# Narrow gate and router products with the small weight stationary

## The edit

The narrow products are made the other way round. Each pair of weight parts lies side by side (high columns, then low ones, for each chunk of `narrow_r`), and this is now the stationary operand, read as a window of 128 columns of which the first 16 or 32 matter; the rest is the next chunk's or zero. The 256 tokens stream, first `xh` and then `xl`, one pair of matmuls for each of the eight chunks, each pair waiting for its own chunk of `xl`: 16 matmuls in place of 48. All four products of parts are made. The result lies in bank 4 with weight columns on the partitions. DVE copies its 16 or 32 rows to `rows2` (`thin_out`), and PE turns it back and adds the high and the low rows with four f32 matmuls against parts of the identity (`narrow_sums`). At the first two calls these stand in the middle of the slab behind (`between`), at the router directly behind `narrow`. At the first call the copy stands behind the cut of unit 0, at the second and third in front of the cut that follows `turned`.

`narrow_r` is zeroed by GpSimd at the start, and ACT waits for the constants before it writes there. To make room, the slot numbers `iot` move into the shared `area` and are written behind the root of the last block's norm, with a semaphore `slots` for DVE.

The diff, cut to its core:

```diff
--- before.py
+++ after.py
@@ -65,7 +65,6 @@
         upp = sb("upp", [P, 7, P], U8)
-        iot = sb("iot", [P, CAP])
         mhalf = sb("mhalf", [P, 16])
@@ -74,10 +73,10 @@
-        narrow_r = sb("narrow_r", [P, 2 * DC * 2 * GD_H], F32R)
+        narrow_r = sb("narrow_r", [P, 2 * DC * 2 * GD_H + 96], F32R)
         def narrow_parts(n):
-            return narrow_r[:, 0:2 * DC * n].rearrange("p (a c n) -> p a c n", a=2, c=DC)
+            return narrow_r[:, 0:2 * DC * n].rearrange("p (c a n) -> p a c n", a=2, c=DC)
@@ -130,7 +129,7 @@
         osq = view(12352, 2048, "p (g d) -> p g d", g=16)
-        rows2 = sb("rows2", [GD_H, 2, S])
+        rows2 = sb("rows2", [4 * GD_H, 2, S])
         sqb = xn[:, :, :].rearrange("p b (h t) -> p b h t", h=4)
@@ -142,6 +141,7 @@
         eyg = view(4864, D)
+        iot = view(5888, CAP)
         fgain = view(6144, D)
@@ -166,6 +166,7 @@
         masks = sem("masks")
+        slots = sem("slots")
         pack_t = sem("pack_t")
@@ -178,6 +179,7 @@
         small_hi, small_lo = sem("small_hi"), sem("small_lo")
+        thin_pe, thin_ev = sem("thin_pe"), sem("thin_ev")
         ev0, ev0v = sem("ev0"), sem("ev0v")
@@ -381,10 +383,9 @@
             own(pool.memset(mhalf[:, :], -0.5))
+            own(pool.memset(narrow_r[:, :].bitcast(F32), 0.0))
             own(pool.iota(xorI[:, 0, :], pattern=[[1, P]], base=0, channel_multiplier=0))
             own(pool.iota(xorI[:, 1, :], pattern=[[0, P]], base=0, channel_multiplier=1))
-            own(pool.iota(iot[:, :], pattern=[[1, CAP]], base=0, channel_multiplier=0,
-                          allow_small_or_imprecise_dtypes=True))
             settled()
@@ -412,6 +413,8 @@
             roots(5, TC, 1)
+            pool.iota(iot, pattern=[[1, CAP]], base=0, channel_multiplier=0,
+                      allow_small_or_imprecise_dtypes=True).then_inc(slots, 1)
             roots(6, TC, 1)
@@ -452,6 +455,7 @@
             act.wait_ge(par_in, 16 * N_PAR)
+            act.wait_ge(consts, 1)
             small_high(w_if, w_if_r)
@@ -746,18 +750,25 @@
+            def thin_out(m, n):
+
+                dve.wait_ge(thin_pe, m)
+                dve.tensor_copy(rows2[0:2 * n, 0, :], bank[4][0:2 * n, 0:S]).then_inc(thin_ev, 1)
+
             small_low(1, w_if, w_if_r)
...
             turned(0, gcol(0))
+            cuts.to(0)
+            thin_out(1, 2 * ML_H)
             cuts.to(CUT - 1)
...
             dve.wait_ge(par_in, 16 * N_PAR)
-            dve.tensor_tensor(G, bank[4][:, 0:16].rearrange("p (c n) -> p c n", c=TC),
+            dve.tensor_tensor(G, bank[4][:, S:S + 16].rearrange("p (c n) -> p c n", c=TC),
                               bif[:, :].unsqueeze(1).to_broadcast([P, TC, 8]), ALU.add).then_inc(g0_dve, 1)
@@ -898,11 +909,12 @@
             turned(3, gcol(3))
+            thin_out(2, 2 * GD_H)
             cuts.to(2 * GDN0 - 1 + CUT)
...
             dve.wait_ge(g1_pe, 1)
-            bk = bank[4][:, 0:32].rearrange("p (c n) -> p c n", c=TC)
+            bk = bank[4][:, S:S + 32].rearrange("p (c n) -> p c n", c=TC)
             own(dve.tensor_copy(SB[:, :, 0:8], bk[:, :, 0:8]))
@@ -1059,6 +1071,7 @@
             turned(5, gcol(4))
+            thin_out(3, NE)
             cuts.to(MU0 + AHEAD - 1)
@@ -1075,7 +1088,9 @@
             dve.wait_ge(r_pe, 1)
-            step(dve.tensor_copy(t8(0), bank[4][:, 0:16].rearrange(r16, c=TC)))
+            step(dve.tensor_copy(t8(0), bank[4][:, S:S + 16].rearrange(r16, c=TC)))
+
+            dve.wait_ge(slots, 1)
@@ -1236,7 +1251,7 @@
-            def tall(k, at, fresh=None):
+            def tall(k, at, fresh=None, between=None):
@@ -1251,6 +1266,8 @@
                         ins.then_inc(unit_used, 1)
+                    if c == 3 and between is not None:
+                        between()
@@ -1270,13 +1287,23 @@
-            def narrow(wr, n):
-
+            def narrow(i, n):
+
+                for c in range(DC):
+                    fresh_part(i, c)
+                    both = narrow_r[:, 2 * n * c:2 * n * c + P]
+                    mm(bank[4][:, 0:S], both, xh[:, c, :], start=(c == 0), stop=False, skip_group_check=True)
+                    ins = mm(bank[4][:, 0:S], both, xl[:, c, :], start=False, stop=(c == DC - 1),
+                             skip_group_check=True)
+                ins.then_inc(thin_pe, 1)
+
+            def narrow_sums(m, n):
+
+                pe.wait_ge(thin_ev, m)
                 for t in range(TC):
-                    v = slice(t * P, (t + 1) * P)
-                    for c in range(DC):
-                        ins = three(bank[4][:, n * t:n * (t + 1)], xh[:, c, v], xl[:, c, v], wr[:, 0, c, :],
-                                    wr[:, 1, c, :], start=(c == 0), stop=(c == DC - 1))
+                    o, parts = bank[4][:, S + n * t:S + n * (t + 1)], rows2[0:2 * n, 0, t * P:(t + 1) * P]
+                    mm(o, parts, ident[0:2 * n, 0:n], start=True, stop=False)
+                    ins = mm(o, parts, ident[0:2 * n, n:2 * n], start=False, stop=True)
                 return ins
@@ -1288,10 +1315,9 @@
             pe.wait_ge(pack_e, 1)
-            pe.wait_ge(hT_lo[0], DC)
             pe.wait_ge(small_lo, 1)
-            narrow(w_if_r, 2 * ML_H).then_inc(g0_pe, 1)
-            tall(0, 6)
+            narrow(0, 2 * ML_H)
+            tall(0, 6, between=lambda: narrow_sums(1, 2 * ML_H).then_inc(g0_pe, 1))
@@ -1403,16 +1429,18 @@
             pe.wait_ge(res[1], 4)
-            pe.wait_ge(hT_lo[3], DC)
             pe.wait_ge(small_lo, 2)
-            narrow(w_ba_r, 2 * GD_H).then_inc(g1_pe, 1)
-
-            def gdn_in(s):
+            narrow(3, 2 * GD_H)
+
+            def gdn_in(s, between=None):
                 at = 2 * ((s + 3) % 4)
...
                     pe.wait_ge(ssq_ev, 2 * (s - 3))
-                (tall if s < 6 else flat)(GDN0 + s, at)
+                if s < 6:
+                    tall(GDN0 + s, at, between=between)
+                else:
+                    flat(GDN0 + s, at)
@@ -1424,7 +1452,7 @@
-            gdn_in(0)
+            gdn_in(0, lambda: narrow_sums(2, 2 * GD_H).then_inc(g1_pe, 1))
@@ -1537,9 +1565,9 @@
             pe.wait_ge(res[2], 4)
-            pe.wait_ge(hT_lo[5], DC)
             pe.wait_ge(small_lo, 3)
-            narrow(w_rt_r, NE).then_inc(r_pe, 1)
+            narrow(5, NE)
+            narrow_sums(3, NE).then_inc(r_pe, 1)
             pe.wait_ge(r_dve, 2)
...
             mm(bank[5][:, 0:8], incl[:, :], sel[:, 0:8], start=True, stop=True)
```

## What the kernel has to compute

```python
x += mlstm(rms_norm(x))     # chunkwise linear attention with input and forget gates, 4 heads
x += swiglu(rms_norm(x))    # 3584 hidden columns
x += gdn(rms_norm(x))       # gated delta net: conv on q/k/v, beta and decay per head, 8 heads
x += moe(rms_norm(x))       # top 2 of 8 experts, 3584 hidden columns each
out = rms_norm(x)
```

```python
p = (h @ w_in).astype(f32)            # mLSTM: last 8 columns are the gates i, f of 4 heads
gates = (gates + b_if).transpose(0, 2, 1)
log_i, log_f = gates[:, :4], log_sigmoid(gates[:, 4:])

p = h @ w_in                          # GDN: last 16 columns are b and a of 8 heads
beta = sigmoid(b_raw)
g = -(exp(a_log) * softplus(a_raw + dt_bias))

logits = t @ router                   # MoE: 8 columns, one for each expert
top_v, top_i = top_k(logits, 2)
top_w = softmax(top_v)
```

## The kernel as it stood

| | us |
|---|---|
| median of 3 runs | 1766.14 |
| lowest and highest of them | 1765.75, 1771.73 |
| span of the profiled execution | 1769.8 |
| PE, DVE, ACT busy in it | 1674.5, 1250.4, 1007.6 |

### Its profile

How to read it: one execution, slowest core, us unless ns; L and a number is a source line. 1 busy time by engine, 2 the same in 40 slices (tenths; PEclk the granted TensorE clock), 3 DMA queues, 4 the chain that set the end, 5 groups by cost and what they waited for, 6 DMA issues and landing times.

```text
span 1769.8 us, 22626 instructions
## 1 busy us (share of the span) xinstructions
PE 1674.5 (95%) x8742; PEld 1304.4 (74%) x8742; DVE 1250.4 (71%) x1103; ACT 1007.6 (57%) x837; POOL 16.6 (1%) x36
## 2 busy tenths in 40 slices
PE   7999999998989977999999999999999999999996
PEld 6868999988876976676666666676776776776764
DVE  3544545553974554688787887887887887887886
ACT  4444343434472223576776776776775776776774
POOL 0000000000000010000000000000000000000000
PEclk9989999997999987999999999999999999999998
DMA  8523555552441003599899899898997997998993
GB/s 284 174 94 121 189 190 191 184 174 80 139 140 70 1 1 107 205 363 345 311 355 349 302 365 346 310 362 324 345 371 282 361 366 290 366 362 299 370 359 117
DMA packets 192469, 440.84 MB, mean 249 GB/s; under 512 B 10393, under 2 KB 10530, under 8 KB 192418
## 3 DMA queue, kind: packets, MB, share of 16 engines
q1 hardware_dynamic: 192274, 439.59, 69.4%
q10 hardware_dynamic: 144, 0.52, 0.1%
HBM read 439.04 MB, written 1.05 MB: 249 GB/s over the span
## 4 chain that ended last, share of the span: by engine, by line
PE 88%; DVE 6%; ACT 3%; issue 2%; POOL 1%; SPq 0%; DMA 0%; DVEq 0%; ACTq 0%; POOLq 0%
PE bank L1206 25%; PE bank L1208 25%; PE bank L1207 25%; PE bank L1560 2%; DVE wlo L259 2%; ACT whi L254 2%; PE bank L1636 1%; PE bank L1507 1%; PE bank L1496 1%; PE bank L1506 1%; PE bank L1573 1%; DVE area L954 1%; PE bank L1213 1%; POOL rs L404 1%; PE bank L1514 1%
## 5 line engine op out<-in xcount | busy, mean ns | idle before, releaser
L259 DVE TENSOR_TENSOR wlo<-raw,whi 128x2048 fp32r<-128x2048 f32 x417 | 947.7, 2289 | 293.9 <-ACT whi L254 292.5
L254 ACT ACTIVATE whi<-raw 128x2048 fp32r<-128x2048 f32 x417 | 796.2, 1916 | 345.1 <-PE bank L1208 345.1
L1206 PE MATMUL bank<-whi,hTr 128*96 128x512 f32 (+1 forms) x1056 | 423.0, 401 | 1.5 <-DVE hTr L1139 1.1
L1208 PE MATMUL bank<-whi,hTr 128*96 128x512 f32 (+1 forms) x1056 | 416.8, 395 | 0.0
L1207 PE MATMUL bank<-wlo,hTr 128*96 128x512 f32 (+1 forms) x1056 | 414.6, 393 | 0.0
L1206 PE MATMUL bank<-whi,hr 128*96 128x512 f32 (+1 forms) x560 | 225.5, 403 | 19.0 <-DVE hr L1152 17.5
L1206 PEld LDWEIGHTS bank<-whi,hTr 128*96 128x96 f32 (+1 forms) x1056 | 175.2, 166 | 69.8 <-issue 2.2
L1208 PEld LDWEIGHTS bank<-whi,hTr 128*96 128x96 f32 (+1 forms) x1056 | 174.8, 166 | 69.8
L1207 PEld LDWEIGHTS bank<-wlo,hTr 128*96 128x96 f32 (+1 forms) x1056 | 175.6, 166 | 67.3 <-issue 2.1
L1208 PE MATMUL bank<-whi,hr 128*96 128x512 f32 (+1 forms) x560 | 224.2, 400 | 0.0
L1207 PE MATMUL bank<-wlo,hr 128*96 128x512 f32 (+1 forms) x560 | 222.9, 398 | 0.0
(11 more groups left out here) (261 smaller groups left out, 1158.7 us busy)
## 6 DMA issues: line engine op xcount, KB each, us to landing
raw<-in_l_moe_w_gate SPq DMA_DIRECT2D x114, 1024.0 KB, 5.6
raw<-in_l_moe_w_up SPq DMA_DIRECT2D x113, 1024.0 KB, 6.5
raw<-in_l_moe_w_down SPq DMA_DIRECT2D x112, 1024.0 KB, 6.3
raw<-in_l_gdn_w_in SPq DMA_DIRECT2D x16, 1024.0 KB, 5.4
raw<-in_l_ffn_w_gate SPq DMA_DIRECT2D x14, 1024.0 KB, 5.1
raw<-in_l_ffn_w_up SPq DMA_DIRECT2D x14, 1024.0 KB, 5.0
raw<-in_l_ffn_w_down SPq DMA_DIRECT2D x14, 1024.0 KB, 4.9
raw<-in_l_ml_w_in SPq DMA_DIRECT2D x12, 1024.0 KB, 9.0
```

What stands on the lines that cost most here:

```text
L254: act.activation(whi[:, u % CUT, :], raw[:, u % RAW, :], ACT.Copy).then_inc(hi_ok, 1)
L259: dve.tensor_tensor(wlo[:, u % CUT, :], raw[:, u % RAW, :], whi[:, u % CUT, :].bitcast(F32), ALU.subtract) \
L1206: mm(o, sh, mh, start=start, stop=False, skip_group_check=True)
L1208: return mm(o, sl, mh, start=False, stop=stop, skip_group_check=True)
```

## A guess before measuring

PE was taken to bound the kernel, busy 1674.5 of 1769.8 us, with narrow products paid by instruction count. Gains of 6.4 + 9.5 + 6.8 = 22.7 us off the median 1766.14 gave 1743.5 us, range 1735.5 to 1751.5.

## Timing with the edit

The edit saved 1.5% of the run time.

| | us |
|---|---|
| forecast, with its range | 1743.5 (1735.5 to 1751.5) |
| changed kernel, median of 4 | 1740.73 (1736.52 to 1744.18) |
| before beside it, median of 4 | 1768.32 (1765.75 to 1771.73) |
| ratio, 95% interval | 0.9849 (0.9835 to 0.9863) |
| span of the profiled execution, before and after | 1769.8, 1736.0 |

What follows compares the result with a forecast made beforehand.

Steps and rivals of the forecast that it cites:

- the price of an instruction: Narrow calls: at the low clock a matmul with 128 stationary columns takes 0.213 us for 8 or 256 streamed columns.
- First call: First gate call: slab starts at 20.15, not 27.42, gaining 7.3 us; sums in its middle lose 0.9; net 6.4.
- Second call: Second gate call: slab 9.7 us earlier, sums lose 0.9, earlier clock rise gives 0.7; net 9.5.
- Third call: Router call: first router step moves from 702.81 to 696.0, 6.8 us gained, with DVE's cut ending last.
- Passing on: Expert stage: it shifts as a whole with its earlier start, rather than transfers keeping its end.
- Sum: All three calls: 6.4 + 9.5 + 6.8 = 22.7 us gained.
- off the median: Whole kernel: 22.7 us subtracted from the runs' median 1766.14, not the profiled span 1769.8, giving 1743.5.
- The experts' ends: Expert stage: clock drops at six of eight ends, 1.6 us each; nothing fixes which, so 4 us allowed either way.
- (a): Rival, all calls: clock rises with the new `narrow` already, 7 us more gained, 1736.5; chance 0.08.
- (b): Rival, all calls: new narrow matmuls cost double, 0.43 us, giving 3 x 3.4 back, 1753.7; chance 0.04.
- (c): Rival, gate calls: gates come too late behind both cuts, 1.9 us lost at each of two calls, 1747.3; chance 0.05.
- (d): Rival, gate calls: f32 sums mid-slab let the clock fall and stay low, 54 us lost, 1797; chance 0.02.

Runs made afterwards that it cites:

- wide_stream: Kernel before with the streamed window of its 48 narrow matmuls a call widened to 128 columns; 48 starts in 10.27 us, no whole-kernel time given.
- wide_256: Kernel before with the streamed window of its 48 narrow matmuls a call widened to 256 columns; ratio 0.9925 (two runs).
- all_chunks: Changed kernel with each narrow product waiting for the last chunk of `xl` before its first matmul; 1744.73 us in one run.
- early_late: Changed kernel with first unit's cut ahead of the turned tokens and third expert unit's cut behind the first selection; 1737.32 and 1735.82 us.
- sums_late: Changed kernel with the sums put behind the slab instead of in its middle, at both gate calls; 1753.46 us in one run.

## Looking back

### Why the prediction was right

**What bounds the kernel, and the price of an instruction.** Right for what was needed. With 128 and 256 columns streamed the spacing stays at 0.213 us while the level is low (`wide_stream`, `wide_256`), so 48 matmuls with 128 stationary columns were rightly priced by their count. What sets that price is not shown. Nor is the count all of it: `wide_256` keeps the 48 and gets half of the gain from the clock.

**First call, 7.3 - 0.9 = 6.4.** The slab came 7.1 to 7.5 us earlier, behind a new wait of 2.55 us (2.4 forecast). `narrow` was priced at the low level, 3.4 us, and ran at the high one in 3.1, paced by DVE; the wait for the cut hid the difference. The sums took 0.98 us. The stage behind grew by 1.15 us against its like, 91.65. Net 6.0 (27.48 + 91.65 against 20.33 + 92.80).

**Second call, 9.7 - 0.9 + 0.7 = 9.5.** The slab moved by 9.7 against `turned(3)` (13.55 to 3.87). The term that was mis-sized is the clock's: half of 1.5 us was taken, but the slab started at the high level in the second call of every trace of the changed kernel, and the stage behind shrank by 0.6 us in place of growing by 0.2. Net 10.3.

**Third call, 6.8.** The router's first step came 7.3 us earlier against `turned(5)` (13.73 to 6.42), with the copy 0.41 for 0.45. The cut set the time, as said. The gather took 6.4 us in place of 6.2, which leaves 7.1 at the first expert matmul.

**Passing on.** Right: the expert stage keeps its length to 0.3 us while its start moves by 23 us and more.

**Sum.** 22.7 against 23.4 from the like traces and 24 to 29 from the first runs. The step "off the median" was weaker than it looked: it took the median of three runs as the level from which to subtract, and the profiled execution had met a stretch of low clock that most don't. The forecast was right by its mechanism and a little small by the clock at the second call. That it lies within 3 us of the first median is in part luck: two of those four runs stand near 1737 and two near 1744, and the forecast was taken from three runs of before.

**The experts' ends.** This step was wrong in its reason. The allowance of 4 us rested on nothing fixing which ends meet the low clock. In both executions of before and in all three of after there are six, in the same places against the stage's start. What moves an execution by 4 to 6 us is earlier, in the head stage and behind the second slab. The ends can differ, though: `all_chunks` and the two traces of `early_late` have four or five, worth 1.6 to 3.1 us. For the range it made no difference.

**Rivals.** (a), the high clock with the new `narrow`, came about in `narrow` itself at all three calls: at the first the level was high from its first or second matmul on, though not by its doing (the repetition of before has a granted clock of 1.00 from 14.0 to 17.2 too), at the second and third the spacing falls from 0.21 to 0.12 us after 10 to 14 of the 16. It paid only at the second, where the slab began at the high level. At the first call the wait follows and about 16 of the slab's matmuls are slow, as many as in the repetition of before; at the router the gather is no faster. (b) is out (starts 0.21 us apart or less at the second and third call, 0.39 a pair at the first). (c) is out: no wait in front of the running sums until the sums are moved (`sums_late`). (d) is out: the granted clock stays high behind the sums, with matmuls of 0.28 us from 29 us on.

### What to carry to other kernels

Where one operand of a product is narrow, hold it stationary and stream the wide one: here a matmul over 128 stationary columns cost the same for 8 streamed columns as for 256 at the low clock, and with the wide stream the clock rose during the call, where it had stayed low with the narrow one. Look for what starts late because an operand is consumed in the wrong order (here 3 us a call), and put the step back to the old layout where half a slab covers the vector work that hangs on it. When two profiles differ by more than their medians, compare them stage by stage with the granted clock beside, and take a second profile of each before explaining the surplus.

### What the runs showed of the hardware

- At the low level float32r matmuls over 128 stationary columns started 0.213 us apart with 8, 16, 128 and 256 streamed columns (before, `wide_stream`, `wide_256`).
- The clock didn't rise during 10.3 us of gapless matmuls that stream 128 columns each (`wide_stream`), and rose 4 us into the same call when they stream 256 (`wide_256`). The instructions stood equally close in both until then.
- Waits of PE of 2.4 and 3.0 us in front of the running sums went with stages longer by 4.9 and 3.8 us, since the matmuls behind them ran at the low level (`sums_late`, one run).
- Two executions of the kernel before differed by 5.9 us of span through low clock in one stage, 6.6 us there, with all other stages 0.7 us the other way together.
